# GpSimd takes eight of the 24 products of selected key blocks and q, and the page look-up moves behind them

**Trace summary.** One profiled execution on the slowest core, in us unless ns is written; L12 is line 12 of the kernel. 1 busy time (PEld: TensorE's weight loads), 2 busy tenths in 40 slices (PEclk: granted clock), 3 DMA queues, 4 the chain that ended last, 5 costly groups with the idle time before them and its releaser, 6 DMA issues.

```text
span 448.2 us, 8983 instructions
## 1 busy us (share of the span) xinstructions
PE 396.4 (88%) x2770; PEld 189.1 (42%) x2770; DVE 262.1 (58%) x742; ACT 120.7 (27%) x276; POOL 255.0 (57%) x376
## 2 busy tenths in 40 slices
PE   5795999999999699998999999979999998999333
PEld 3552354344533254454463464424434443344322
DVE  1164276556644486658865897557557785579410
ACT  3310120000212355564763264421231011000101
POOL 5777406673567406672777647662779356768100
PEclk9898999999999799999999999998999999999658
DMA  8999249997699909996799569994999459955400
GB/s 259 401 388 344 51 165 337 344 322 227 185 351 381 257 19 278 356 258 209 244 364 276 156 202 334 361 301 167 321 360 330 127 144 334 350 136 140 142 2 4
DMA packets 78558, 111.22 MB, mean 248 GB/s; under 512 B 45832, under 2 KB 46984, under 8 KB 78512
## 3 DMA queue, kind: packets, MB, share of 16 engines
q0 software_dynamic: 22576, 71.45, 46.6%
q1 hardware_dynamic: 45296, 23.97, 20.1%
q10 hardware_dynamic: 10640, 15.24, 10.7%
HBM read 106.31 MB, written 4.29 MB: 247 GB/s over the span
## 4 chain that ended last, share of the span: by engine, by line
DMA 34%; PE 22%; POOL 13%; DVE 12%; issue 11%; ACTq 3%; DVEq 2%; ACT 1%; POOLq 1%; SPq 0%
DMA K<-in_cache_k,kidx 30%; PE PA L1034 14%; POOL K L872 9%; DVE ksum L1599 4%; PE SB L978 3%; ACTq L698 2%; PE GB L1159 2%; DMA V<-in_cache_v 2%; DMA V<-in_page_table 1%; PE DC L1190 1%; POOL rstd L888 1%; DVEq L1597 1%; POOL V L698 1%; POOL rstd L887 1%; DVEq L1598 1%
## 5 line engine op out<-in xcount | busy, mean ns | idle before, releaser
L872 POOL DMA_INDIRECT K<-in_cache_k,kidx x128 | 138.9, 1085 | 117.3 <-DVE ksum L1599 61.5
L1034 PE MATMUL PA<-wbuf,hT 128*128 128x512 f32 x384 | 182.9, 617 | 0.0
L713 DVE TENSOR_TENSOR ksum<-K 128x512 f32<-128x512 f32 x128 | 87.8, 691 | 89.2 <-DMA K<-in_cache_k,kidx 82.6
L1034 PEld LDWEIGHTS PA<-wbuf,hT 128*128 128x128 f32 x384 | 70.3, 195 | 80.2 <-issue 79.0
L698 POOL DMA_DIRECT2D V<-in_cache_v x128 | 76.4, 597 | 27.7 <-issue 21.0
L1143 PE MATMUL PA<-wbuf,hT 128*128 128x512 f32 x128 | 58.1, 600 | 0.1
L1599 DVE TENSOR_TENSOR ksum<-K,qb 128x128 f32<-128x128 f32 x192 | 41.5, 284 | 9.2 <-issue 3.9
L1159 PE MATMUL GB<-ksum,win 128*32 128x512 f32 x256 | 35.0, 619 | 8.2 <-DVE ksum L713 8.0
L1143 PEld LDWEIGHTS PA<-wbuf,hT 128*128 128x128 f32 x128 | 23.3, 190 | 28.4 <-issue 28.0
L1034 PE MATMUL PA<-hT,wbuf 128*128 128x512 f32 x64 | 29.4, 602 | 0.0
L1614 DVE TENSOR_REDUCE sc<-ksum 128x48 f32<-128x3072 f32 x8 | 26.8, 3350 | 0.2
(11 more groups left out here) (206 smaller groups left out, 350.0 us busy)
## 6 DMA issues: line engine op xcount, KB each, us to landing
wbuf<-in_w_in ACTq DMA_DIRECT2D x5, 2048.0 KB, 9.0
V<-in_cache_v SPq DMA_DIRECT2D x240, 32.0 KB
V<-in_cache_v POOLq DMA_DIRECT2D x128, 32.0 KB, 3.1
wbuf<-in_w_out ACTq DMA_DIRECT2D x2, 2048.0 KB, 12.8
wbuf<-in_w_in SPq DMA_DIRECT2D x4, 512.0 KB, 7.9
wbuf<-in_w_in SPq DMA_DIRECT2D x1, 2048.0 KB
K<-in_cache_k,kidx POOLq DMA_INDIRECT x128, 8.1
qb<-q_rows SPq DMA_DIRECT2D x8, 256.0 KB
```

What stands on the lines that cost most here:

```text
L713: eng.tensor_tensor(ksum[:, n % SUMS, :], K[:, n, 0, :], K[:, n, 1, :], ALU.add).then_inc(s_dsum, 1)
L872: pool.indirect_dma_start(K[:, n, :, :].rearrange("p r w -> p (r w)"), None, k_rows, bass.IndirectOffsetOnAxis(ap=kidx[:, b, n:n + 1], axis=0)
L1034: last = pe.matmul(bank[:, :], lhs, rhs, start=(kc == 0), stop=(kc == KC - 1))
```

**Starting point.**

| | us |
|---|---|
| median of 3 runs (lowest to highest) | 453.04 (448.95 to 459.64) |
| the profiled execution's own time | 450.06 |
| its span in the trace | 448.2 |
| busy: PE / DVE / ACT / POOL | 396.4 / 262.1 / 120.7 / 255.0 |
| chain of waits that ended last, largest shares | key loads in flight 30%, PE projections (L1034) 14%, POOL key-load issue (L872) 9%, VectorE products (L1599) 4% |

**Task.**

```
k_full = cache_k[page_table[:, :own_first]]...reshape(Bd, n_full, MOBA_BLOCK, H, D)   # 16 blocks of 256 keys
kmean = mean(k_full, axis=2)
gate = einsum('bhtd,bnhd->bhtn', qf, kmean)
_, sel = top_k(gate, 3)                       # 3 blocks for each of 8 heads: 24 (head, block) pairs
...
s = einsum('bhtd,bhtkd->bhtk', qf, kg) * scale      # q times the 256 keys of each selected block
scores.append(s - slopes * distance)
...
p = softmax(concatenate(scores)); out = sum of p times the selected values
```

**Patch.** GpSimd multiplies the last eight of the 24 pairs (all heads of the third choice), VectorE the first 16, in four parts of four. The selected block numbers get a semaphore of their own (`s_top`), on which GpSimd starts. The page numbers go to a tile of their own, `selP`. The page look-up `pg` stands behind VectorE's products for all requests but the last. What waited for VectorE's last product (key loads, q, the sum `sr`) now waits for both engines. The scheduler gets new durations, and the order of the steps is worked out anew from them.

```diff
+SHARE = 8
-                       ("Q", "key value weight")):
+                       ("Q", "value key weight")):
-            deps = [("DVE", ("ex", b - 1, PARTS - 1))] if b else []
+            deps = [("DVE", ("ex", b - 1, PARTS - 1)), ("POOL", ("ex", b - 1))] if b else []
-        for s in ([("pg", b)] + parts if b == B - 1 else parts[:1] + [("pg", b)] + parts[1:]) + [("sr", b)]:
+        for s in ([("pg", b)] + parts if b == B - 1 else parts + [("pg", b)]) + [("sr", b)]:
-            add("DVE", "gate", s, {"ex": 1.7, "pg": 1.2, "sr": 3.4}[s[0]], *deps)
+            if s[0] == "sr":
+                deps.append(("POOL", ("ex", b)))
+            add("DVE", "gate", s, {"ex": 1.15, "pg": 1.2, "sr": 3.4}[s[0]], *deps)
+        add("POOL", "extract", ("ex", b), 5.0, ("DVE", ("ga", b)))
-                add(eng, "fetch", ("fetch", b, hh, k), 7.0, ("DVE", ("pg", b)), *free, *more)
+                add(eng, "fetch", ("fetch", b, hh, k), 4.9 if eng == "POOL" else 6.1, ("DVE", ("pg", b)), *free, *more)
-POOL_LANES = "root tiny load fetch"
+POOL_LANES = "extract root tiny load fetch"
+        selP = sb("selP", [32, 2, 32], I32)
...
-                    eng.load(regs, selT[row:row + 1, b % 2, 4 * hh:4 * hh + 4])
+                    eng.load(regs, selP[row:row + 1, b % 2, 4 * hh:4 * hh + 4])
...
+        def multiply_selected(eng, b, which, name):
+            rows = {}
+            for x in which:
+                rows.setdefault(x // H, []).append(x % H)
+            for k, heads in rows.items():
+                regs = [eng.alloc_register(f"blk{name}{b}_{k}_{x}") for x in heads]
+                eng.load(regs, selT[k:k + 1, b % 2, heads[0]:heads[-1] + 1])
+                for x, r in zip(heads, regs):
+                    col = HEAD[x] * HD
+                    n = eng.snap(r, min_val=0, max_val=NB - 1)
+                    last = eng.tensor_tensor(kq[:, x * TOP + k, :, :],
+                                             K[:, bass.ds(n, 1), :, col:col + HD].rearrange("p a r d -> p (a r) d"),
+                                             qb[:, col:col + HD].unsqueeze(1).broadcast_to([P, 2, HD]), ALU.mult)
+                for r in regs:
+                    eng.free_register(r)
+            return last
...
+                elif kind == "ex":
+                    b = s[1]
+                    pool.wait_ge(s_top, b + 1)
+                    multiply_selected(pool, b, range(H * TOP - SHARE, H * TOP), "p").then_inc(s_extp, 1)
...
                     if b >= 1 and n == 0:
                         pool.wait_ge(s_ext, b)
+                        pool.wait_ge(s_extp, b)
...
-                    link(dve.transpose(selT[:, b % 2, :], selw[:, :]))
+                    dve.transpose(selT[:, b % 2, :], selw[:, :]).then_inc(s_top, 1)
+                    dve.wait_ge(s_top, b + 1)
...
-                    if part >= 1 or b == B - 1:
-                        dve.wait_ge(s_sel, b + 1)
-                    size = H * TOP // PARTS
...
+                    size = (H * TOP - SHARE) // PARTS
+                    last = multiply_selected(dve, b, range(size * part, size * (part + 1)), f"d{part}")
```

More of the change, by code:

```diff
@@ L254, in make_plan @@
         parts = [("ex", b, i) for i in range(PARTS)]
-        for s in ([("pg", b)] + parts if b == B - 1 else parts[:1] + [("pg", b)] + parts[1:]) + [("sr", b)]:
+        for s in ([("pg", b)] + parts if b == B - 1 else parts + [("pg", b)]) + [("sr", b)]:
             deps = [("ACT", ("mb", b - 1))] if s[0] == "sr" and b else []
-            add("DVE", "gate", s, {"ex": 1.7, "pg": 1.2, "sr": 3.4}[s[0]], *deps)
+            if s[0] == "sr":
+                deps.append(("POOL", ("ex", b)))
+            add("DVE", "gate", s, {"ex": 1.15, "pg": 1.2, "sr": 3.4}[s[0]], *deps)
+        add("POOL", "extract", ("ex", b), 5.0, ("DVE", ("ga", b)))
         if b:
-            add("SP", "spread", ("qb", b), 3.0, ("DVE", ("ex", b - 1, PARTS - 1)))
+            add("SP", "spread", ("qb", b), 3.0, ("DVE", ("ex", b - 1, PARTS - 1)), ("POOL", ("ex", b - 1)))
         add("PE", "score", ("bc", b), 0.3, ("DVE", ("pg", b)), ("DVE", ("sr", b)))
@@ L562, in hymba_kernel @@
         s_ext = sem("selected_k_times_q")
+        s_extp = sem("selected_k_times_q_by_pool")
+        s_top = sem("selected_blocks_ready")
         s_scr = sem("selected_k_scored")
@@ L789, in _ @@
                         sp.wait_ge(s_ext, b)
+                        sp.wait_ge(s_extp, b)
                     sp.dma_start(qb[:, :], q_rows[b:b + 1, :].broadcast_to([P, W])).then_inc(s_qb, 16)
@@ L1585, in _ @@
                     link(dve.tensor_copy(selw[0:H, TOP:3 * TOP].rearrange("h (k j) -> h k j", j=2), vals[:, :, 1:3]))
-                    dve.transpose(selT[:, b % 2, :], selw[:, :]).then_inc(s_sel, 1)
+                    dve.transpose(selP[:, b % 2, :], selw[:, :]).then_inc(s_sel, 1)
                 elif kind == "ex":
                     b, part = s[1], s[2]
-                    if part >= 1 or b == B - 1:
-                        dve.wait_ge(s_sel, b + 1)
-                    size = H * TOP // PARTS
[L1592 to L1606, removed]
+                    size = (H * TOP - SHARE) // PARTS
+                    last = multiply_selected(dve, b, range(size * part, size * (part + 1)), f"d{part}")
                     if part == PARTS - 1:
@@ L1611, in _ @@
                     dve.wait_ge(s_ext, b + 1)
+                    dve.wait_ge(s_extp, b + 1)
                     if b >= 1:
```

**Forecast.** The prediction took the chain of key loads through eight requests and TensorE, busy 396 of 448 us, as bounds. Seven shorter gaps give some 27 us, 18 to 20 counted: from 450 to 431 us, range 421 to 446.

**Outcome.** The edit cost 0.74% of the run time.

The changed kernel takes 454.19 us as a median of 26 runs (450.86 to 460.53), the kernel before 451.32 us in as many (446.44 to 459.64). The ratio is 1.0074, with a 95% interval of 1.0048 to 1.0099: slower by three quarters of a per cent. The profiled execution of the changed kernel took 455.81 us by its own time, with a span of 454.2 us in the trace, against 450.06 and 448.2 us before.

The account below looks back on a forecast made before the run.

Parts of the forecast that it names:

- GpSimd's products: Eight products on GpSimd beside VectorE's, estimated at 0.5 to 0.65 us each, so 4 to 5.2 us with the start.
- VectorE's products: VectorE has 16 products instead of 24 per hand-over, at 1.30 us for six: 3.5 us instead of 5.2.
- The seven hand-overs: Gaps from written block numbers to the next request's key loads: about 5.5 us instead of 9.4, some 27 us over seven.
- the 3.0 us between the two groups of products: The look-up with its surroundings on VectorE, 3.0 us in the hand-over, was to move behind the products.
- What reaches the end: Of some 27 us saved in the seven gaps, 18 to 20 us were to shorten the whole kernel, from 450 to 431 us.
- some 30 us of TensorE's idle time ahead of the tail: TensorE idles 52 us in all; only about 30 us of it lie ahead of 395 us, limiting what reaches the end.
- The forecast's strongest other way: GpSimd's products over 1.1 us each or behind its fetches and roots; gap stays 9 to 10 us, time 456 us.

**Why the prediction was wrong.**

The change was forecast to bring the kernel to 431 us; it came out at 454.2 us, 0.7% slower than before. **The main cause is the fixed order of steps that the scheduler derived anew with the change.** With that new order and all 24 products still on VectorE the kernel took 473.4 us, 22 us more than the kernel before (451.0 us beside it). The sum of its seven load phases, from the first key load of a request to its gates, was 270.9 us, like the changed kernel's 274.4 and unlike the 249.0 before. With the split alone, in the old order, the kernel took 451.7 us and the load phases 252.2 us. In the new order the split of the products is worth 19 us, in the old one nothing; the new order's cost and the split's gain nearly cancel.

Point by point:

- **GpSimd's products.** They were put at 0.5 to 0.65 us each, from one-input work on the same shape at 384 ns. Eight took 3.80 us, 0.475 us each, a little below the estimate. What they do to VectorE was put at nothing.
- **VectorE's products.** Sixteen were put at 3.5 us, at the pace of 1.30 us for six. They took 5.41 us. Sixteen alone took 3.55 us in the kernel before, 222 ns each. In the changed kernel those that run beside GpSimd's products take 540 ns each by the trace, the rest 279 ns as before (285), and while both engines multiply VectorE starts one only every 0.46 us, at GpSimd's pace. So VectorE spends as long on its sixteen as on 24 alone (5.3 us at 222 ns each): the eight that were taken from it saved it no time.
- **The seven hand-overs.** They were to shrink by 27 us, to about 5.5 us each. They shrank by 17.5 us, from 69.4 to 51.9 us in sum. Only the two parts together did it: the first hand-over took 9.5 us before, 8.2 us with the split alone in the old order, 9.2 us with the new order and look-up last but no split, and 6.7 us with both. The forecast also took the 3.0 us between the two groups of products for the look-up and its surroundings, to be moved away; 1.8 us of them, from 207.6 to 209.5 us, were the prompt's own steps on VectorE. Such steps still stand ahead of the products or between them in some hand-overs, and the two longest of the seven took 8.1 and 10.9 us.
- **What reaches the end: the step that failed.** "I count 18 to 20 us of the 27" took the rest of the kernel as it was, with idle time on TensorE that a shorter chain could draw on. The forecast counted some 30 us of TensorE's idle time ahead of the tail (29.7 us up to the last gate product), and the change was to use 18 to 20 of them. It rose to 39.3 us instead. The diff changed the scheduler's durations, priorities and dependencies, and so the order on every engine. The new order put request 6's first key sums behind 400 projection matmuls in place of 424, though its keys were asked for no earlier (first load at 314.3 us, before at 313.0 us). TensorE stood idle for 6.9 us until 326.1 us, waiting for them. It then came late to the last request's key sums, 20.4 us after that request's first key load in place of 13.8, though it worked through that load phase without a stop: the phase took 40.6 us in place of 34.6. None of the gain reached the end; the last gate product came at 404.6 us, before at 397.0.
- **The forecast's strongest other way**, GpSimd's products at over 1.1 us each or stuck behind its fetches, with 456 us: the time came near, but not for that reason.

How firmly TensorE is shown: with every second projection matmul left out of both kernels, the load phases grow with the change by 11.6 us instead of 25.4, the last one not at all, and the change becomes a gain, 444.9 to 440.3 us. How firmly the DMA engines are ruled out as the main cause: with seven eighths of the bytes of the value fetches cut from request 1 on (9.6 of 111.2 MB), the change cost 12 us (445.6 to 457.7), with the phases growing by 23.6 us. Two things stay open. The first is the 11.6 us that remain with TensorE relieved. 8.8 us of it lie in request 5's load phase (33.1 to 41.9 us), where the new order drops the residual rows and a weight load right ahead of the keys or among them. Moving the residual rows away alone gave back about 1 us of the total, which is not clear of noise; the weight load was not tried. The second is which edit of the scheduler did it. Putting the look-up back between the products, with the order worked out anew, gave 462.4 us and load phases of 270.7 us, so its place is not the cause by itself; the durations and the priorities were not changed one at a time.

**What to carry to other kernels.**

In a kernel whose order is computed from estimated durations, a change of the estimates is a second change, and possibly the larger one. Measure it apart: run the new order with the old work and the new work in the old order, before crediting or blaming the work that was moved. A shorter gap on one chain is worth only what the in-order engine that serves the next stage can follow: look where its steps stand in its order, not at its idle share. And price work moved beside another engine by the pace that both keep together: here eight products moved to GpSimd cost VectorE as much as they saved it.

**What the runs showed of the hardware.**

VectorE's product of two SBUF tiles (128x128, float32) takes nearly twice as long while GpSimd multiplies tiles of the same shape. The first request's products, as least, median and greatest ns of one, with the start of the first and the last in us: in the changed kernel VectorE's while GpSimd multiplied and GpSimd's own, and then sixteen of VectorE's in the kernel before, with nothing beside them:

```profile
L733 DVE TENSOR_TENSOR ksum<-K,qb x8: 539/540/547, 58.8 to 62.0; 128x128 f32<-128x128 f32 x8
L733 POOL TENSOR_TENSOR ksum<-K,qb x8: 499/501/557, 58.6 to 61.9; 128x128 f32<-128x128 f32 x8
...
L1599 DVE TENSOR_TENSOR ksum<-K,qb x16: 284/286/292, 63.6 to 66.9; 128x128 f32<-128x128 f32 x16
```

The durations of neighbours overlap, so the starts give the pace: eight of VectorE's and eight of GpSimd's in the same 3.8 us, one of each every 0.46 us or so, against one of VectorE's every 0.22 us alone. The Trainium skill, "SBUF — State Buffer", section "Who interferes with whom", says that a VectorE instruction with two SBUF inputs contends with a GpSimd instruction that reads SBUF. This trace agrees, and adds the price: while both multiply, each of VectorE's products takes the time of two.

TensorE's idle 7 us in the changed kernel cost more than themselves. Windows of its trace around them (start and end, busy us and instructions of PE, PEld, DVE, ACT and POOL, granted clock, DMA share, GB/s):

```profile
310.00:319.00 9.00, 8.49 (x74) 3.72 (x74) 8.86 (x22) 0.55 (x2) 7.46 (x12) 1.00 0.98 335
319.00:326.00 7.00, 0.17 (x1) 0.00 (x0) 3.69 (x9) 2.58 (x4) 5.19 (x6) 0.70 1.03 325
326.00:330.00 4.00, 3.90 (x12) 1.20 (x13) 1.98 (x6) 0.00 (x0) 3.22 (x4) 0.50 1.06 348
330.00:334.00 4.00, 4.00 (x10) 1.60 (x8) 1.35 (x2) 0.00 (x0) 3.20 (x4) 0.74 1.07 330
```

The granted clock was at its upper level (1.00, 2.4 GHz) up to 319 us, fell during the idle time, and stood at its lower level (0.50, 1.2 GHz) in the first 4 us of work behind it. The eight matmuls of the key sums took 1.94 us there instead of 1.06.

Last, the DMA engines were nearly idle in the second of the changed kernel's hand-overs (a share of 0.04, where it had been 0.43). It looks like the cause in the trace, and it is not the main one: with most bytes of the value fetches cut in both kernels, the change cost 12 us and not less.
